# Hybrid decoder trunk on eight cores: new orders of work on three engines ahead of w_out, first weights in two loads, layer norm on 136 columns

**Trace summary.** The page is one execution under the profiler, slowest core; times in us unless marked ns, Lnnn a source line. Parts: engine busy times, 40 slices in busy tenths (PEclk is TensorE's granted clock), DMA queues, the critical chain, the costliest instruction groups (busy, mean ns, idle before and its releaser), DMA issues.

```text
span 344.2 us, 5406 instructions; the slowest of 8 cores (340.8 to 344.2 us)
## 1 busy us (share of the span) xinstructions
PE 288.2 (84%) x1942; PEld 234.0 (68%) x1942; DVE 138.0 (40%) x370; ACT 92.9 (27%) x148; POOL 9.5 (3%) x32
## 2 busy tenths in 40 slices
PE   0269999899699399939940769999999999999993
PEld 0135655686354157726640669999999999999993
DVE  0115644668759939185299314441111100100002
ACT  1241233756561183302920251211001000000001
POOL 2000000000000200000030000000000000000000
PEclk9999999999899699987975769999999999999999
DMA  6999999999975705897991008778879978710001
GB/s 190 308 343 327 339 331 320 319 319 328 345 251 194 238 7 169 309 300 242 308 335 50 0 2 273 239 256 292 289 263 305 296 252 303 275 33 2 0 2 66
DMA packets 15017, 77.61 MB, mean 225 GB/s; under 512 B 3856, under 2 KB 5008, under 8 KB 6288
## 3 DMA queue, kind: packets, MB, share of 16 engines
q1 hardware_dynamic: 14992, 77.27, 68.0%
HBM read 76.57 MB, written 0.70 MB: 225 GB/s over the span
## 4 chain that ended last, share of the span: by engine, by line
PE 70%; DVE 10%; ACT 9%; issue 5%; DMA 4%; SPq 1%; DVEq 0%; ACTq 0%
PE ps L878 46%; PE ps L885 8%; PE ps L901 5%; DMA raw<-w_ada 4%; PE ps L853 3%; PE ps L826 2%; DVE conv_a L635 2%; PE ps L990 2%; DVE cb L653 2%; DVE m L694 1%; PE ps L1012 1%; ACT gx L456 1%; PE ps L835 1%; DVE gx L691 1%; ACT mx L499 1%
## 5 line engine op out<-in xcount | busy, mean ns | idle before, releaser
L878 PE MATMUL ps<-ff,raw 128*128 128x136 f32 x512 | 60.3, 279 | 0.0
L878 PEld LDWEIGHTS ps<-ff,raw 128*128 128x128 f32 x512 | 59.8, 190 | 0.0
L878 PE MATMUL ps<-h,raw 128*128 128x136 f32 x448 | 52.3, 279 | 0.6 <-DVE h L786 0.6
L878 PEld LDWEIGHTS ps<-h,raw 128*128 128x128 f32 x448 | 52.0, 190 | 0.7 <-issue 0.7
L635 DVE SCALAR_TENSOR_TENSOR conv_a<-ga,par,conv_a 128x166 f32<-128x166 f32 x120 | 38.9, 390 | 0.0
L878 PEld LDWEIGHTS ps<-h_a,raw 128*128 128x128 f32 x192 | 27.8, 201 | 11.7 <-issue 11.1
L754 DVE SCALAR_TENSOR_TENSOR x_own<-ps,mod,x_own 128x128 f32<-128x128 f32 (+1 forms) x32 | 7.8, 284 | 68.0 <-PE ps L878 59.6
L878 PE MATMUL ps<-h_a,raw 128*128 128x166 f32 (+1 forms) x192 | 29.4, 311 | 6.3 <-DVE mod L603 5.3
L885 PE MATMUL ps<-h_full,raw 128*128 128x344 f32 (+1 forms) x96 | 33.3, 486 | 0.0
L878 PE MATMUL ps<-h_full,raw 128*128 128x344 f32 (+1 forms) x96 | 29.3, 457 | 0.0
L878 PEld LDWEIGHTS ps<-h_full,raw 128*128 128x128 f32 x96 | 18.3, 194 | 12.2 <-issue 3.5
(11 more groups left out here) (128 smaller groups left out, 260.6 us busy)
## 6 DMA issues: line engine op xcount, KB each, us to landing
raw<-w_mm SPq DMA_DIRECT2D x44, 1024.0 KB, 6.5
raw<-w_ada SPq DMA_DIRECT2D x24, 1024.0 KB, 17.0
h_full<-xt SPq DMA_DIRECT2D x8, 516.0 KB, 21.5
x_own<-xt SPq DMA_DIRECT2D x1, 544.0 KB, 21.1
y<-h SPq DMA_DIRECT2D x2, 272.0 KB, 2.1
par<-par_d SPq DMA_DIRECT2D x1, 209.0 KB, 6.7
wg<-wga SPq DMA_DIRECT2D x2, 64.0 KB, 23.6
wg<-wgx SPq DMA_DIRECT2D x2, 64.0 KB, 18.5
```

The costliest lines, as they stand in the source:

```text
L878: last = mm(ps[:, bank(name), 0:width], piece_at(n)[:, k * P:(k + 1) * P], operand(k0 + k), start=(k0 + at == 0), stop=(k0 + at == of - 1))
```

**Timings so far.**

| what | value |
|---|---|
| time, median of 3 runs (lowest to highest) | 345.67 us (345.55 to 345.9) |
| profiled execution: time of its own | 345.86 us |
| profiled execution: span of its slowest core (all cores) | 344.2 us (340.8 to 344.2) |
| TensorE matmul busy | 288.2 us, 84% |
| VectorE busy | 138.0 us, 40% |
| ScalarE busy | 92.9 us, 27% |
| DMA | 77.61 MB, mean 225 GB/s |
| granted TensorE clock, mean of the slowest core | 0.939 |
| chain that ended last | PE 70%, DVE 10%, ACT 9%, issue 5%, DMA 4% |

**Computes.**

```python
mod = silu(c) @ w_ada + b_ada                       # 6 blocks of 1024: shift, scale, gate, twice
h = rms_norm(x, g_mix) * (1 + sc_m) + sh_m
u = h @ w_in + b_in                                 # u_val, u_glu, u_rec, u_y: 512 columns each
ga = u_val * sigmoid(u_glu)
ca = causal_dwconv(ga, width 31) + conv_a_b         # group A
ya = silu(layer_norm(ca, ln_a_g, ln_a_b))
cb = causal_dwconv(u_rec, width 4) + conv_b_b       # group B
log_a = -8 * sigmoid(cb @ w_gate_a + b_gate_a) * softplus(-lam)
b = sqrt(-expm1(2 * log_a)) * sigmoid(cb @ w_gate_x + b_gate_x) * cb
h_t = exp(log_a) * h_{t-1} + b_t                    # linear recurrence over time
yb = h_t * gelu(u_y)
x = x + gt_m * (concat[ya, yb] @ w_out)
x = x + gt_f * (relu(h2 @ w_up) ** 2 @ w_down)      # h2 = modulated rms_norm(x)
y = rms_norm(x, g_final)
# D_MODEL 1024, D_FF 4096, all float32; states of both convolutions and of the recurrence are returned too
```

**Modification.**

- TensorE: the four group A strips 4 to 7 come between the recurrent strips of pairs 2 and 3, ahead of the gates of pair 2; three steps of `ada` stand ahead of the first group A strip, and thirteen behind the last recurrent strip.
- ScalarE: `gate_out(0, 0)` and `decay(0)` come before the second gate's output, decays wait for one gate only, sigmoids 2 and 3 and GELU 0 come earlier.
- VectorE: both first convolutions come before the GLU; `taps(n)` is placed between evictions, recurrences and convolutions, and emits only taps whose input is there (`ready`).
- Start: `par` comes in two loads, the part that is needed first ahead of everything; the first recurrent weights come as the columns of k = 0 and 1 (256 of 1024) and, two tiles later, the rest. `LAG` sets for each tile whether the modulation product stands before, between or behind the two recurrent products; the softplus of lambda moves two tiles later.
- Layer norm: the mean's result is subtracted on the core's own 136 columns instead of all 166 (`xc`), so the squares, the variance and the scaling have 136 as well; the silu is one instruction for each of the four tiles, and w_out's product waits for each tile by itself. `turn(2)` and the modulation's output come behind the squares.

The order of the parameters in `par` and the removal of the old list of TensorE's order (it is in the kernel above) are left out below.

```diff
 STEPS = [(MOD, i) for i in range(KD)] + [(WMM, P_REC), (WMM, P_REC + 1)]
-STEPS += [(WMM, n) for n in range(4)] + [(MOD, s) for s in mods(0)]
-STEPS += [(WMM, P_REC + 2)] + [(MOD, s) for s in mods(1)] + [(WMM, P_REC + 2)] + [(MOD, s) for s in mods(2)]
-STEPS += [(WMM, P_REC + 2)] + [(MOD, s) for s in mods(3)] + [(WMM, P_REC + 3)] + [(MOD, s) for s in mods(4)]
-STEPS += [(WMM, P_REC + 3)] + [(MOD, s) for s in mods(5)] + [(WMM, P_REC + 3)]
-for _n in range(4):
-    STEPS += [(WMM, 4 + _n)] + [(MOD, s) for s in mods(6 + _n)]
-for _n in range(J):
-    STEPS += [(WMM, P_Y + _n)] + [(MOD, s) for s in mods(10 + _n)]
+STEPS += [(MOD, KD + 0), (MOD, KD + 1), (MOD, KD + 2), (WMM, 0), (WMM, 1), (WMM, 2), (WMM, 3), (WMM, P_REC + 2),
+          (WMM, P_REC + 2), (WMM, 4), (WMM, 5), (WMM, P_REC + 2), (WMM, P_REC + 3), (WMM, 6), (WMM, P_REC + 3),
+          (WMM, 7), (WMM, P_REC + 3), (MOD, KD + 3), (WMM, P_Y + 0), (MOD, KD + 4), (WMM, P_Y + 1), (MOD, KD + 5),
+          (MOD, KD + 6), (MOD, KD + 7), (MOD, KD + 8), (MOD, KD + 9), (MOD, KD + 10), (MOD, KD + 11), (WMM, P_Y + 2),
+          (MOD, KD + 12), (MOD, KD + 13), (MOD, KD + 14), (WMM, P_Y + 3), (MOD, KD + 15)]
 STEPS += [(WMM, n) for n in range(P_OUT, PIECES)]
 
 
...
@@ -96,9 +85,10 @@
 
 
 
-STRIPS = [("rec", 0, i) for i in range(NC)] + [("rec", 1, 0)] + [("a", n) for n in range(4)]
-STRIPS += [("rec", 2, i) for i in range(NC)] + [("rec", 3, i) for i in range(NC)]
-STRIPS += [("a", 4), ("turn", 1)] + [("a", n) for n in range(5, N_A)] + [("y", j) for j in range(J)]
+STRIPS = [("rec", 0, i) for i in range(NC)] + [("rec", 1, 0)]
+STRIPS += [("a", 0), ("a", 1), ("a", 2), ("a", 3), ("rec", 2, 0), ("rec", 2, 1), ("a", 4), ("a", 5), ("rec", 2, 2),
+           ("rec", 3, 0), ("a", 6), ("rec", 3, 1), ("a", 7), ("rec", 3, 2), ("y", 0), ("y", 1), ("turn", 1),
+           ("y", 2), ("y", 3)]
 STRIPS += [("out", d) for d in range(KD)] + [("none",)]
 STRIPS += [("up", f) for f in range(NF)] + [("down", d) for d in range(KD)]
 RING = 4
...
+
+
+W_FIRST = 2
+W_REST = 2
+
+
+LAG = (0, 0, 0, 1, 2, 2, 2, 2)
+
+
+LAMBDA = 4
 
 
 def trunk(nc, xt, c2, par_d, w_ada, w_mm, wga, wgx, y, tail_a, tail_b, h_last):
...
@@ -315,13 +318,19 @@
                 sp_.dma_start(h_full[:, i, 0:TOK], xt[:, i, :]).then_inc(x_in[i], 16)
 
             sp_.dma_start(c_in_t[:, :, :], c2).then_inc(c_in, 16)
+            sp_.dma_start(par[:, 0:PAR_FIRST], par_d[:, 0:PAR_FIRST]).then_inc(par_first, 16)
             load(0)
-            sp_.dma_start(par[:, :], par_d).then_inc(par_in, 16)
             tile(0)
-            load(1)
+            at = slice(0, W_FIRST * P)
+            sp_.dma_start(raw[:, 2 * SLOT_OF[1][0]:2 * SLOT_OF[1][0] + 2, at], w_mm[LOADS[1][1], :, :, at]).then_inc(w_first, 16)
             for i in range(1, KD):
                 tile(i)
                 load(i + 1)
+                if i == W_REST:
+                    at = slice(W_FIRST * P, D)
+                    sp_.dma_start(raw[:, 2 * SLOT_OF[1][0]:2 * SLOT_OF[1][0] + 2, at],
+                                  w_mm[LOADS[1][1], :, :, at]).then_inc(raw_in[SLOT_OF[1][0]], 16)
+            sp_.dma_start(par[:, PAR_FIRST:N_PAR], par_d[:, PAR_FIRST:N_PAR]).then_inc(par_in, 16)
             load(KD + 1)
             load(KD + 2)
             sp_.wait_ge(wg_zero, 1)
@@ -399,20 +408,25 @@
             act.wait_ge(c_in, 16)
             act.activation(c_t[:, :, :], c_in_t[:, :, :], ACT.Sigmoid).then_inc(c_sig, 1)
 
+            def row_of(k):
+                act.wait_ge(mm_done, MOD_DONE[k])
+                if k >= 2:
+                    act.wait_ge(turn_m_mm, k - 1)
+                act.activation(row_m[:, k % 2, :], ps[:, ADA_BANK, 0:PAIR], ACT.Copy).then_inc(row_m_out, 1)
+
+            row_of(0)
             for k in range(KD):
                 act.wait_ge(x_in[k], 16)
                 if k >= SQ:
                     act.wait_ge(acc_done, k - 2)
                 at = 0 if k == 0 else 1 + k % 2
                 act.activation(sq[:, at, :], h_full[:, k, 0:TOK], ACT.Square).then_inc(sq_done, 1)
-                act.wait_ge(mm_done, MOD_DONE[k])
-                if k >= 2:
-                    act.wait_ge(turn_m_mm, k - 1)
-                act.activation(row_m[:, k % 2, :], ps[:, ADA_BANK, 0:PAIR], ACT.Copy).then_inc(row_m_out, 1)
-                if k == 1:
+                if k > 0:
+                    row_of(k)
+                if k == LAMBDA - 1:
                     own(act.activation(sp[:, 0, :], col("lam", 0, J), ACT.Abs))
                     act.activation(sp[:, 1, :], sp[:, 0, :], ACT.Exp, scale=-1.0).then_inc(k_a, 1)
-                if k == 2:
+                if k == LAMBDA:
                     act.wait_ge(k_d, 1)
                     act.activation(sp[:, 3, :], sp[:, 2, :], ACT.Ln).then_inc(k_a, 1)
             for i, (t0, t1) in enumerate(SQ_COLS):
@@ -458,46 +472,51 @@
 
             def decay(j):
                 mj, aj = m[:, j % 2, :], a[:, j % 2, :]
-                act.wait_ge(th_done, 2 * j + (1 if j in (2, 3) else 2))
+                act.wait_ge(th_done, 2 * j + 1)
                 act.activation(aj, mj, ACT.Exp, scale=k4[:, 1, j:j + 1], bias=k4[:, 1, j:j + 1]).then_inc(a_done, 1)
                 act.wait_ge(a_done, j + 1)
                 own(act.activation(mj, mj, ACT.Tanh, scale=k4[:, 0, j:j + 1], bias=k4[:, 0, j:j + 1]))
                 act.activation(mj, mj, ACT.Sqrt).then_inc(m_done, 1)
 
+            def gelu(j):
+                act.wait_ge(mm_done, w_done(P_Y + j))
+                act.activation(gel[:, j, :], ps[:, bank(("y", j)), 0:MY], ACT.Gelu_apprx_tanh,
+                               bias=col("b_in", 3 * J + j)).then_inc(gelu_done, 1)
+
+            act.wait_ge(k_d, 2)
             rec_bias(0)
             rec_bias(1)
-            act.wait_ge(k_d, 2)
             sigmoid(0)
             sigmoid(1)
-            for j in range(2):
-                gate_out(j, 0)
-                gate_out(j, 1)
-                decay(j)
+            gate_out(0, 0)
+            decay(0)
+            gate_out(0, 1)
+            gate_out(1, 0)
+            decay(1)
+            sigmoid(2)
             rec_bias(2)
+            gate_out(1, 1)
+            sigmoid(3)
+            rec_bias(3)
             gate_out(2, 0)
+            gelu(0)
+            gate_out(2, 1)
             decay(2)
-            gate_out(2, 1)
             row(1)
-            rec_bias(3)
-            sigmoid(2)
-            sigmoid(3)
             gate_out(3, 0)
             decay(3)
             gate_out(3, 1)
-            for j in range(J):
-                act.wait_ge(mm_done, w_done(P_Y + j))
-                act.activation(gel[:, j, :], ps[:, bank(("y", j)), 0:MY], ACT.Gelu_apprx_tanh,
-                               bias=col("b_in", 3 * J + j)).then_inc(gelu_done, 1)
+            gelu(1)
+            gelu(2)
+            gelu(3)
             row(2)
             act.activation(spare[:, 0:1], eps[:, :], ACT.Ln)
             act.wait_ge(ln_mm, 2)
-            root(rstd[:, :], ps[:, VAR_BANK, 0:OWN_A], rsa_done)
+            root(rstd[:, :], ps[:, VAR_BANK, 0:MY], rsa_done)
             act.activation(spare[:, 1:2], eps[:, :], ACT.Silu)
             act.wait_ge(xs_done, 1)
             for j in range(J):
-                for dst, src in ((slice(0, OWN), slice(0, OWN)), (slice(OWN, MY), slice(GA_S, OWN_A))):
-                    last = act.activation(mx[:, j, dst], conv_a[:, j, src], ACT.Silu, scale=col("lng", j), bias=col("lnb", j))
-            last.then_inc(ya_done, 1)
+                act.activation(mx[:, j, :], xc[:, j, :], ACT.Silu, scale=col("lng", j), bias=col("lnb", j)).then_inc(ya_done, 1)
             act.activation(spare[:, 2:3], eps[:, :], ACT.Ln)
 
             def square(d, done):
...
@@ -671,6 +691,7 @@
                 dve.wait_ge(ga_done, i + 2)
                 at = ga[:, i:i + 2, 0:HALO]
                 dve.tensor_scalar(at, at, keep[:, RESETS - 1:RESETS], None, ALU.mult).then_inc(gam_done, 1)
+                ready[0] = KA * (i + 2)
 
             def recur(j):
                 at_state = slice(R_S - 1, R_S)
@@ -695,42 +716,51 @@
                 dve.tensor_scalar(h_own[:, j, 0:OWN], mj[:, SEQ - OWN:SEQ], 0.5, None, ALU.mult)
                 dve.tensor_scalar(h_own[:, j, OWN:MY], mj[:, R_S:NR], 0.5, None, ALU.mult).then_inc(own_done, 1)
 
-            for j in range(2):
-                for i in range(NC):
-                    evict(j, i)
+            for i in range(NC):
+                evict(0, i)
+            for i in range(NC):
+                evict(1, i)
             conv_b(0)
+            conv_b(1)
             glu(0)
             glu(1)
             mask(0)
-            started[0] = True
-            conv_b(1)
-            taps(12)
+            taps(15)
+            evict(2, 0)
+            taps(20)
+            evict(2, 1)
             recur(0)
-            evict(2, 0)
-            evict(2, 1)
+            taps(11)
+            evict(2, 2)
+            glu(2)
+            taps(11)
+            evict(3, 0)
             recur(1)
```

(231 more changed lines are left out.)

4 lines of the change are left out of this document (removed).

**After the run.** New time over old: 0.904, so faster.

| what | before | after |
|---|---|---|
| time | 345.78 us | 312.7 us (312.67 and 312.71) |
| ratio, 95% interval | | 0.904 (0.902 to 0.906) |
| profiled execution: its own time; span of the slowest core | 345.86; 344.2 us | 312.71; 311.0 us |
| third sum of squares starts on TensorE: end of the start stage | 60.48 us | 64.04 us |
| the same, median of the eight cores | 59.6 us | 63.9 us |

A forecast was written before the change was run, and what follows sets the result against it. The prediction took VectorE's conv and recurrence work to bound the kernel between h_full and w_out. Its terms were 345.7 - 24 (middle) - 4 (start) - 2 (layer norm) - 1.5 (clock) = 314 us, range 306 to 326.

The forecast's parts named there:

- The middle stage: Normalised h_full to w_out: taps made ready earlier fill VectorE's waits, saving 24 of 34 us idle.
- the 10 us left over: Middle stage: about 10 of VectorE's 34 us idle stay, from walking the new orders with old durations.
- VectorE as what sets the pace: Between normalised h_full at 61 us and w_out at 201 us, VectorE's conv and recurrence work sets the pace.
- The start: Load of w_ada landing at 19.6 us: 0.96 MB less ahead, 3 us, and two products before it; 4 us saved.
- 2 us for the layer norm: Behind the taps: layer norm on 136 columns, not 166, and silu in four pieces, not eight, save about 2 us.
- The clock term: At the tail: fewer stalls ahead of it should lose less to the low clock, about 1.5 us saved.
- The rival: Middle stage: gate outputs behind decay and GELU stall TensorE through one gate bank; about 348 us, chance of slower 0.03.

**Why the forecast held as a whole and failed at the start.**

**The main cause.** The kernel went from 345.8 to 312.7 us because VectorE's work between the normalised h_full and the layer norm, about 90 us of it before and after, now stands nearly without gaps. It was idle for 38.9 of 128.6 us and is idle for 6.2 of 96.0 us. This stage alone shortened by 32.7 us of 33.2. VectorE's 124 taps, 0.31 us each, are done while TensorE and ScalarE prepare the next recurrence. With the placed taps taken out, and every other new order kept, the kernel took 341.3 us, 28.6 us more.

**The engines no longer take turns.** Between the same marks the chain that ended last ran for about 64 us on TensorE, 25 on VectorE and 24 on ScalarE, and runs for about 77, 11 and 2 us now: in most of the stage TensorE's own work follows on itself. TensorE's idle time fell from 27.8 to 5.9 us. Its busy time fell from 100.8 to 90.1 us besides, as the granted clock rose from 0.88 to 0.99; how many of the 32.7 us that is no run separates.

**What makes the gaps fillable and short.** Two orders had to change for that. With group A's strips 4 to 7 behind the gates of pair 2 again, the second 62 taps are not ready in time: VectorE waited 9.9 us for them, the last recurrence started 13.0 us later, and the cores that kept their clock took up to 324.3 us in place of 311.0. With ScalarE's decays behind both gate outputs again, decay 1 waited 12.0 us for TensorE's second gate, and the kernel took 326.2 and 327.0 us, some 14 us more. The three losses add up to more than the gain, so they overlap: each order is worth its full price only with the others in place.

**The middle stage: right in kind, too small in size.** The forecast took 24 us for it, out of 34 us of idle time ahead of evictions, GLU and recurrences, by leaving 10 us idle. These three waits fell to 0.1 us, and the stage gave 32.7 us. The term that was mis-sized is the 10 us left over: hardly any remained, and the forecast counted nothing for TensorE's products in this stage at a higher clock.

**VectorE as what sets the pace: right for the tail, wrong for the rest.** The forecast said that VectorE's work sets the pace of the middle. Before, that holds for the last 14 us, from the last recurrence to the end of the taps; ahead of them VectorE waited 34 us for the others. In the changed kernel TensorE is busy 55.0 of 55.0 us from 68 to 123 us, and with 31 us of taps moved behind it the last recurrence started only 1.4 us earlier. The chain runs mostly on TensorE to about 142 us, and from there on VectorE through the last two recurrences, 16 us. No run has a faster VectorE; as an estimate from these rows, it could shorten little beyond those 16 us.

**The start: the step that failed.** Forecast was a gain of 4 us: 0.96 MB less ahead of the second load of modulation weights, at 319 GB/s, and two recurrent products ahead of its use. The stage's end came 3.6 us later instead (4.3 by the median of the cores), and the whole old start, sum included, brought the kernel from 312.7 to 308.4 us. Three things were missed.

First, the bytes bought no time. The weights in question landed at 18.9 us in place of 19.6 (medians), 0.8 us sooner and not 3. The rest of the first weights, 0.75 MB, stands two tiles later in the same queue, and with the loads split a core moved 261 GB/s in the first 30 us in place of 279. So the weights of tile 3 landed at 31.9 us in place of 29.5. The Trainium skill, "DMA: Bandwidth & Descriptors", section "Queues, rings and completion order", says that each DMA engine takes the descriptors of a ring in their order. The order of landings agrees: on the slowest core the rest, issued at 6.9 us, landed at 26.7 us, and tile 3's weights, issued at 9.5 us, at 31.9 us.

Second, with the modulation behind the recurrent products the steps product, row, turn and scale stand bare: TensorE is busy 15.0 of 20 us from 20 to 40 us, where with the old order it is busy 19.4. With the modulation of tiles 2 and 3 first again the stage ended 1.9 us sooner by the median, and the kernel took 310.5 us.

Third, the second sum of squares, moved behind a product, left TensorE waiting 1.65 us for ScalarE's root: 1.7 us of the stage's end. With the rest of the start old, putting the sum back brought the kernel from 309.5 to 308.4 us. The forecast did not look at that line of the diff at all.

**Near by luck.** Forecast and measured time lie 1.3 us apart because two errors cancel: the middle gave 8.7 us more than its term, the start 7.6 us less.

**Layer norm and clock.** Forecast were 2 us for the layer norm and 1.5 us for a clock that drops less at the tail. Measured are 3.2 us for the first (11.2 to 8.0), of which the silu alone gives 2.3 us (2.68 to 0.40 us ahead of w_out). Behind it the slowest core gained 0.8 us. Before, its clock was 0.66 in the first 10 us behind the tail (200 to 210 us), now it is 0.88 (170 to 180 us). Six of the eight cores kept theirs there, at 1.00, and needed 140.8 to 141.2 us for the rest, against 143.1 to 143.4 us of six cores before. The clock term was thus right in kind, but the slowest core drew about half of it.

**Tables on ScalarE.** A table load is the time in which ScalarE changes to another set of functions. The new order of decays and GELU costs one more: 15 from 50 to 175 us, against 14 before from 61 to 201 us, at 1283 ns each in both traces. The Trainium skill, "ScalarE: Activation LUTs", section "What ACT_TABLE_LOAD costs", gives the same 1283 ns, which the trace confirms. It adds a drain of about 1380 ns to each; here the next activation starts within 0.02 us of a load's end (load 82.98 to 84.26 us, exponential at 84.28), so here the measured 1.28 us count.

**The rival.** The strongest case for a slower kernel was that gate outputs behind decay and GELU stall TensorE through the one set of gate banks. Such waits exist, but they are 2.8 us in all ahead of the gates.

**Left open.** Whether the later place of the modulation steps matters by itself: four of them put early made the middle 3.1 us longer, but only on cores that were all below their usual clock. How much of the middle's gain is the higher clock. And which of the two split loads lowers the rate of the DMA: they were only put back together.

**What to carry to other kernels.**

Add up the idle time of the engine with the long list of small independent operations, and ask of every wait which of them are ready by then; then bring forward what makes the next ones ready, on every engine on the way, since an order helps only if the others follow. An early first operand wins nothing when the same queue delivers the later ones no sooner: follow the queue to the point where the old order caught up with it. And look at every line that a reordering moves, also the small ones: a sum moved behind one product cost 1.7 us. Compare a stage on all cores: the slowest core alone showed 0.3 us where the median showed 1.9.

**What the runs showed of the hardware that was not expected.**

- Fewer bytes ahead of a load did not bring it sooner by their size. With 0.96 MB less ahead of them the second modulation weights landed 0.8 us sooner (19.6 to 18.9 us), and in the first 30 us a core moved 261 GB/s in place of 279. All three kernels with the old loads moved 277 to 279 GB/s in that time, the eight traces with the split loads 260 to 263.
- A short wait for DMA can be paid twice. After TensorE had waited 2.9 us for the weights of tile 3, its next six recurrent products took 3.66 us in place of 1.99, at a granted clock of 0.52. It is not so each time: on four other cores of the same run waits of 2.1 to 3.2 us were followed by six products in 2.0 us.
